# Constant matmuls in the waits of the layer norms' chains

**Profile.** The page is one execution under the profiler, slowest core; times in us unless marked ns, Lnnn a source line. Parts: engine busy times, 40 slices in busy tenths (PEclk is TensorE's granted clock), DMA queues, the critical chain, the costliest instruction groups (busy, mean ns, idle before and its releaser), DMA issues.

```text
span 3182.3 us, 43568 instructions
## 1 busy us (share of the span) xinstructions
PE 2823.9 (89%) x16467; PEld 2428.0 (76%) x16467; DVE 1684.8 (53%) x2309; ACT 1196.8 (38%) x1314; POOL 1369.3 (43%) x1033
## 2 busy tenths in 40 slices
PE   9799998877999999999998689986787699999986
PEld 3587886666787887878787489976776599999985
DVE  1431227755531315313263742377785689898883
ACT  0221215443321223212243533344342277777752
POOL 0444445886354444545446658956556000000021
PEclk9899999988999999999998789988888799999997
DMA  8332223444222222222223334523323299999970
GB/s 322 134 105 93 93 93 110 162 177 141 79 93 93 95 104 72 101 93 93 93 93 123 120 120 173 185 106 114 125 93 128 104 362 353 362 353 362 357 290 17
DMA packets 70868, 500.05 MB, mean 157 GB/s; under 512 B 7908, under 2 KB 9988, under 8 KB 10436
## 3 DMA queue, kind: packets, MB, share of 16 engines
q1 hardware_dynamic: 67680, 492.86, 42.5%
q10 hardware_dynamic: 3048, 5.18, 0.5%
HBM read 496.71 MB, written 1.29 MB: 156 GB/s over the span
## 4 chain that ended last, share of the span: by engine, by line
POOL 34%; issue 32%; PE 23%; DVE 5%; ACT 1%; POOLq 0%; DMA 0%; DVEq 0%; ACTq 0%
POOL wlo L229 34%; PE bank L279 7%; PE bank L281 7%; PE bank L280 7%; DVE tmp L1771 1%; PE bank L2225 0%; ACT tmp L1733 0%; PE bank L662 0%; DVE tmp L1790 0%; ACT whi L272 0%; DVE wlo L237 0%; DVE small L1773 0%; DVE tmp L1767 0%; DVE hid L2364 0%; DVE work L674 0%
## 5 line engine op out<-in xcount | busy, mean ns | idle before, releaser
L229 POOL TENSOR_TENSOR wlo<-raw,whi 128x512 fp32r<-128x512 f32 x1028 | 1368.8, 1366 | 1782.4 <-ACT whi L256 1679.2
L256 ACT CAST whi<-raw 128x2048 fp32r<-128x2048 f32 x254 | 483.9, 1906 | 1362.2 <-PE bank L281 1361.8
L279 PE MATMUL bank<-xm,whi 128*128 128x512 f32 (+1 forms) x2432 | 845.1, 347 | 101.4 <-POOL wlo L229 39.8
L280 PE MATMUL bank<-xm,whi 128*128 128x512 f32 (+1 forms) x2432 | 835.9, 344 | 0.0
L281 PE MATMUL bank<-xm,wlo 128*128 128x512 f32 (+1 forms) x2432 | 835.1, 343 | 0.0
L279 PEld LDWEIGHTS bank<-xm,whi 128*128 128x128 f32 x2432 | 476.0, 196 | 164.4 <-issue 52.4
L280 PEld LDWEIGHTS bank<-xm,whi 128*128 128x128 f32 x2432 | 476.6, 196 | 49.0 <-issue 0.2
L281 PEld LDWEIGHTS bank<-xm,wlo 128*128 128x128 f32 x2432 | 475.6, 196 | 49.8
L237 DVE TENSOR_TENSOR wlo<-raw,whi 128x2048 fp32r<-128x2048 f32 x141 | 323.2, 2292 | 40.6 <-ACT whi L272 40.6
L858 DVE TENSOR_TENSOR work<-work,bank 128x512 f32<-128x512 f32 (+1 forms) x88 | 54.6, 620 | 532.1 <-ACT work L843 532.1
L279 PE MATMUL bank<-whi,hid 128*128 128x256 f32 x1024 | 296.3, 289 | 7.4 <-DVE bank L2307 7.4
(11 more groups left out here) (360 smaller groups left out, 3819.3 us busy)
## 6 DMA issues: line engine op xcount, KB each, us to landing
raw<-stream SPq DMA_DIRECT2D x422, 1024.0 KB, 4.8
tmp<-stream SPq DMA_DIRECT2D x48, 1024.0 KB, 4.8
h<-x_t ACTq DMA_DIRECT2D x1, 2048.0 KB, 10.2
out<-work ACTq DMA_DIRECT2D x1, 1024.0 KB, 4.8
late_rows<-tmp ACTq DMA_DIRECT2D x36, 4.0 KB
work<-constants ACTq DMA_DIRECT2D x1, 320.0 KB, 3.0
tmp<-constants ACTq DMA_DIRECT2D x1, 256.0 KB, 3.6
work<-constants ACTq DMA_DIRECT2D x1, 256.0 KB, 2.7
```

Source lines behind the costliest of these rows:

```text
L229: last = nc.gpsimd.tensor_tensor(wlo[:, slot, part], raw[:, slot, part], whi[:, slot, part].bitcast(F32), ALU.subtract)
L256: nc.scalar.copy(whi[:, slot, :], raw[:, slot, :]).then_inc(hi_done, 1)
L279: pe.matmul(out, w_hi, x_hi, start=start, stop=False, skip_group_check=True)
L280: pe.matmul(out, w_hi, x_lo, start=False, stop=False, skip_group_check=True)
```

**Timings so far.**

| | before |
|---|---|
| median of 3 runs | 3186.51 us |
| profiled execution | 3184.06 us |
| its span | 3182.3 us |
| TensorE busy | 2823.9 us (89%) |
| VectorE busy | 1684.8 us (53%) |
| ScalarE busy | 1196.8 us (38%) |
| GpSimd busy | 1369.3 us (43%) |
| mean granted TensorE clock | 0.94 |

**Computes.**

```python
def layer_norm(x, g, b):
    mu = jnp.mean(xf, axis=-1, keepdims=True)
    var = jnp.mean(jnp.square(xf - mu), axis=-1, keepdims=True)
    return ((xf - mu) * lax.rsqrt(var + LN_EPS) * g + b).astype(x.dtype)

def modulate(h, shift, scale):
    return h * (1.0 + scale) + shift

def post_norm(h, delta, g, b):
    return layer_norm(DEEPNORM_ALPHA * h + delta, g, b)

def half_ffn(h, shift, scale, gate, w_in, w_out, g, b):
    xm = modulate(h, shift, scale)
    a, u = jnp.split(xm @ w_in, 2, axis=-1)
    y = (jax.nn.silu(a) * u) @ w_out
    return post_norm(h, 0.5 * gate * y, g, b)
```

**Modification.** After the last transposes of a norm, TensorE waits until VectorE has read the first transposed block from the bank, and then multiplies the identity by a 128 x 256 array of ones five times, before it waits for the totals. After the second widening it does the same seven times. The products go to bank 0 and are not read.

```diff
+        def idle_work(pe, n):
+
+            for _ in range(n):
+                pe.matmul(ps(0)[:, 0:SEQ], ident, ones_one[:, :], start=True, stop=True)
+
...
                 self.turn(pe, KD - 1)
                 for i, (sem, n, src) in enumerate(((totalled.sem, self.tot + self.t, total[:, :, 0]),
                                                    (inverted.sem, self.r + 1, scale4[:, 1, :]))):
+                    if i == 0:
+                        pe.wait_ge(chunked.sem, self.ch + self.t)
+                        idle_work(pe, 5)
                     pe.wait_ge(sem, n)
                     for t in range(self.t):
                         last = pe.matmul(ps(6 + i)[:, t * P:t * P + P], src[:, t:t + 1].to_broadcast([P, P]), ident,
                                          start=True, stop=True)
                     last.then_inc(widened.sem, 1)
+                idle_work(pe, 7)
```

**Forecast.** TensorE was taken to set the pace in the stages that gain. Savings of 2.2 and 0.5, 1.3, 2.4, 0.4 and 1.0 make 7.8 us, less 1.0: about 7 us, so 3179.5 us, range 3175.0 to 3185.0.

**Outcome.** About level: a run takes 0.26% less time than it did.

The changed kernel takes 3179.66 us (median of 10 runs, 3177.21 to 3183.73) against 3187.93 us for the kernel before in the same comparison (10 runs, 3184.45 to 3191.67). The ratio is 0.9974, 95% interval 0.9964 to 0.9984: 8.3 us faster, or between 5.1 and 11.5 us by the interval.

The account below looks back on a forecast made before the run.

Parts of the forecast that it names:

- The mechanism: Around the six layer norms: no work is removed; constants in TensorE's waits keep its clock from falling to half, about 7 us.
- The constants fit into the waits: In the four 512-token norms: five matmuls take at most 2.2 us, seven 3.1, within waits of 2.52 and 3.18 us.
- Where TensorE sets the pace behind a norm, the full clock counts for the first blocks: Behind 829, 1209 and 1862 us: 1.3 us, 2.2 plus 0.5 from the second widening, and 2.4 gained.
- Where VectorE sets the pace, only the faster widening counts: Behind the norms of 490 and 1590 us: only faster widening counts, about 0.4 and 1.0 us gained.
- The term that missed most: Last norm, 2071 us, 256 tokens: five constants outlast the 1.19 us wait and delay the chain, charged 1.0 us.
- The delay at the other 256-token norm hides behind GpSimd's split weights: Norm of 1862 us: the five constants' delay of about 1.0 us should hide behind GpSimd's split weights, so not charged.
- The saving reaches the end: Whole kernel: about 7 us gained in stages where TensorE sets the pace, so it should reach the end.
- The way to the other side: Long norms: clock falls anyway, five take 4.4 us, seven 6.2, some 4 us late each, 3201 us; slower, chance 0.08.
- The delay of 1 to 2.5 us that had been feared: With the seven alone: run partly at half clock, they delay the first modulated block, about cancelling what they save there.

**Why the prediction was right, and the terms that were mis-sized.**

The main cause is TensorE's clock. The change removes no work and adds 22 us of it; it keeps TensorE multiplying through two waits around each layer norm, and around and behind five of the six norms the granted clock stays at 1.00 (2.4 GHz) where it had fallen to 0.50 (1.2 GHz). Behind the norm near 1209 us, 21 matmuls run in 4.80 us where 12 ran; behind that near 1862 us, 48 in 5.70 us where 26 ran. The kernel went from 3187.93 to 3179.66 us, a ratio of 0.9974 (0.9964 to 0.9984); the forecast was 3179.5 us. That the two times agree within 0.2 us is luck: the forecast took about 7 us from 3186.51, and the kernel gained 8.3 from 3187.93. The mechanism was right, and the terms of the sum were off by up to 0.8 us each.

That it is the clock, and not the presence of more instructions, was shown by running the same twelve matmuls on 2 columns instead of 256. The clock around the second wait near 1212 us was 0.55, the first blocks ran 11 matmuls in 4.80 us, and the kernel took 3189.70 us against 3187.18, a ratio of 1.0006 (0.9997 to 1.0014). The Trainium skill, "TensorE: Matmul & The Clock Gate", Part 1 on the HAM clock gate, says that throttled is the default and that activity releases the throttle. The changed kernel agrees, with 1.00 through both waits. With 2 columns TensorE was idle for 1.51 us of the first wait, and by the profile busy for 2.99 us of the second, where the clock stayed at half; the busy time of that row does not tell its clock.

Point by point:

- **The constants fit into the waits.** At most 2.2 us for five and 3.1 for seven were reckoned, into waits of 2.52 and 3.18 us. They took 2.32 and 3.19 us, with the ends of the last passes, and 0.36 and 0.46 us of the waits were left.
- **Where TensorE sets the pace behind a norm, the full clock counts for the first blocks.** For the norms near 829, 1209 and 1862 us 1.3, 2.7 and 2.4 us were forecast; the traces show 1.60, 3.00 and 2.21. Of the 3.00 us, 0.61 came at the widenings and 2.39 in the blocks. The forecast had 0.5 and 2.2; the rows it read give 0.67 for the second widening (1.92 less 1.25).
- **Where VectorE sets the pace, only the faster widening counts.** For those near 490 and 1590 us 0.4 and 1.0 us were forecast, and 0.83 and 1.21 measured. The first is half of what came. VectorE began to centre 0.31 us earlier, as the first widening went from 1.47 to 1.16 us, and won 0.51 more at the second, which went from 1.91 to 1.06. Near 1590 us 0.92 came from the first, which went from 2.08 to 1.16 us.
- **The term that missed most.** The forecast charged 1.0 us at the last norm, near 2071 us: it has 256 tokens and a wait for the totals of 1.19 us, into which five constants do not fit. They did finish late, but the chain moved by 0.17 us only. Before the change TensorE was not the last there. Behind the totals VectorE's reciprocal waits for ScalarE's square root, and that for a table load of 1.28 us, as the timelines show, first of the kernel before, then after:

```profile
2070.55 1.28 ACT L628 ACT_TABLE_LOAD   x1
...
2071.84 0.29 ACT L628 ACTIVATE scale<-total,eps 128x2 f32<-128x2 f32 x1
2072.17 0.17 DVE L605 RECIPROCAL scale<-scale 128x2 f32<-128x2 f32 x1 [1.04 <-ACT scale L628]
2072.25 0.73 DVE L618 TENSOR_TENSOR h<-h,bank 128x256 f32<-128x256 f32 x2
```

```profile
2065.27 1.28 ACT L637 ACT_TABLE_LOAD   x1
...
2066.57 0.29 ACT L637 ACTIVATE scale<-total,eps 128x2 f32<-128x2 f32 x1
2066.72 0.61 PE L597 MATMUL bank<-const,total 128*128 128x128 f32 x4
2066.90 0.17 DVE L614 RECIPROCAL scale<-scale 128x2 f32<-128x2 f32 x1 [1.03 <-ACT scale L637]
...
2067.37 1.08 DVE L627 TENSOR_TENSOR h<-h,bank 128x256 f32<-128x256 f32 x3 [0.31 <-PE bank L597]
```

  VectorE takes the reciprocal ahead of the centring, so the widened mean could come 0.8 us late at the price of a 0.31 us wait, of which 0.17 us remained. The Trainium skill, "ScalarE: Activation LUTs", on what a table load costs, gives about 1283 ns for the load itself; the trace agrees with 1.28 us.
- **The delay at the other 256-token norm hides behind GpSimd's split weights.** This held in part, and by another path. Near 1862 us VectorE began to centre 0.70 us later after the totals, and the first matmul came 5.56 us behind them instead of 5.27, so 0.29 us showed and 0.41 was hidden. In both kernels the first matmul waited for VectorE's split of the first block and not for GpSimd's weights, first before, then after:

```profile
1866.05 1.37 DVE L504 TENSOR_TENSOR xm<-tmp,xm 128x256 fp32r<-128x256 f32 x1
...
1867.57 0.55 PE L279 MATMUL bank<-xm,whi 128*128 128x256 f32 x1 [3.60 <-DVE xm L504]
```

```profile
1864.01 0.43 DVE L504 TENSOR_TENSOR xm<-tmp,xm 128x256 fp32r<-128x256 f32 x1
...
1864.58 0.36 PE L279 MATMUL bank<-xm,whi 128*128 128x256 f32 x1 [0.24 <-DVE xm L504]
```

  VectorE's cast and subtraction took 0.79 and 1.37 us before and 1.32 and 0.43 after. In both traces the operation that ran while GpSimd's split ended, at 1867.14 and 1863.83 us, was the long one. That VectorE is slowed by GpSimd there fits these rows, but no run tested it.
- **The saving reaches the end.** The norms' shifts sum to 8.68 us in one pair of traces, and the repeated runs show 8.3 (5.1 to 11.5). The pair itself ends 4.7 us apart, with 1.75 us lost ahead of the first norm and 1.59 us to one drop of the clock in the middle of a half FFN, neither of them in code that was changed. The traces of all four changed kernels, also of the one with 2 columns, are 1.7 to 1.9 us behind at the first norm. With a single trace of the kernel before, faster than each of its timed runs, it stays open whether that is its one execution or the longer program.
- **The way to the other side**, that the clock falls all the same and the constants delay the chain, did not come in the changed kernel: the clock was 1.00 in the waits and the first blocks of the first five norms. Behind the last norm it did fall, in an idle time of 3.36 us behind the seven, and the next sixteen matmuls took 6.73 us against 6.74 before. The price set for this way was also too low by its own figures: five in 4.4 us and seven in 6.2 would be 1.9 and 3.0 us longer than the two waits, 4.9 us in each of four norms and not some 4, so 3206 and not 3201 us.

Which constants matter: with the seven behind the widening alone the kernel took 3182.08 us (0.9981, 0.9971 to 0.9990), with the five ahead of the totals alone 3188.12 us (0.9999, 0.9990 to 1.0008). The five make the widenings fast, but alone they leave the wait ahead of the first block empty, and 12 matmuls took 4.80 us at half clock as before. In the trace of that kernel the six norms still came 3.47 us earlier in sum, and more than that was lost elsewhere; why its time shows none of the 3.47 us stays open. With the seven alone the widenings are slow in places (2.07 and 1.59 us near 1210), but the first blocks ran at full clock. What the five add to the seven lies within the intervals and stays open.

**What to carry to other kernels.**

Behind each wait of two or three microseconds, compare the granted clock of the next few microseconds and the spacing of like matmuls with those of an undisturbed stretch: such a wait can cost time twice, and the second part, here 0.8 to 3.0 us in five of the six norms, is booked as busy time. Work that is thrown away paid most where it fitted into the wait, sat directly ahead of the work that must be fast, and where TensorE, not another engine, set the pace behind it. Judge it by the granted clock behind it and not by its busy time: the 2-column filler looked busy in the second wait and brought nothing.

**What was not expected.**

- With 2-column matmuls TensorE was shown busy for 2.99 of the 3.4 us of the second wait, and the clock stayed at half through the wait and the first blocks.
- The same wait of 2.56 us in the middle of one half FFN left the clock at half in the trace of the changed kernel, at a price of 1.59 us, and at full in the four other traces.
- With the seven alone the clock near 1210 us, at 0.50 through most of the widenings, was back for the constants (0.94 from 1212.7 to 1216.8 us). The delay of 1 to 2.5 us that had been feared was 0.5: the first matmul came 7.31 us behind the totals, against 6.81 before the change, and the norm still gave 1.90 us.
